# The last token tile's four expert rows summed on VectorE alone, behind the closing of tile 6

### What does this kernel compute?

```python
y = lax.map(expert_block, ...)            # act @ w2[e] + b2[e]
y = y.reshape(n_rows, D) * row_w[:, None]
out = jax.ops.segment_sum(y, row_tok, num_segments=n_tok)   # 4 rows for each of 1024 tokens
# reference(): y is the result of moe_ffn, which the lines above end
x = x + ga2 * rmsnorm(y, g_post_ffn[layer])
```

### What was edited?

For tiles 0 to 6 nothing changes but the order at the end. For tile 7, TensorE writes the bias product alone and stops; ScalarE makes no diagonals for it; VectorE adds all four rows, 2 and 3 first. VectorE's order at the end is add(6), finish(5), finish(6), add(7), finish(7), where it was add(6), finish(5), add(7), finish(6), finish(7).

```diff
+        LAST = T - 1
+        by_bias = sem("by_bias")
...
                 for n in range(2):
-                    pe.matmul(bank(n), byT[:, t, :], bias[:, cols(n)], start=True, stop=False)
+                    last = pe.matmul(bank(n), byT[:, t, :], bias[:, cols(n)], start=True, stop=(t == LAST))
+                if t == LAST:
+                    last.then_inc(by_bias, 1)
+                    break
...
-                if 2 <= t + 1 < T:
+                if 2 <= t + 1 < LAST:
                     diagonals(t + 1)
-                act.wait_ge(row_taken, ON_PE * (t + 1))
+                act.wait_ge(row_taken, ON_PE * (t + 1) if t < LAST else ON_PE * LAST + TOPK)
...
             def add(t):
                 s = t % 2
-                dve.wait_ge(row_summed, (TOPK - ON_PE) * (t + 1))
-                for k in range(ON_PE):
+                if t < LAST:
+                    dve.wait_ge(row_summed, (TOPK - ON_PE) * (t + 1))
+                else:
+                    dve.wait_ge(by_bias, 1)
+                sofar = ps[:, 2 + 2 * (t % 3):4 + 2 * (t % 3), :].rearrange("p b n -> p (b n)")
+                for n, k in enumerate(range(ON_PE) if t < LAST else (*LATER, *range(ON_PE))):
                     dve.wait_ge(row_loaded[s][k], 16 * (t // 2 + 1))
-                    sofar = acc[:, s, :] if k else ps[:, 2 + 2 * (t % 3):4 + 2 * (t % 3), :].rearrange("p b n -> p (b n)")
                     dve.scalar_tensor_tensor(acc[:, s, :], yg[:, s, k, :], weights[:, t, k:k + 1], sofar, ALU.mult, ALU.add).then_inc(row_taken, 1)
-                    dve.wait_ge(row_taken, ON_PE * t + k + 1)
+                    dve.wait_ge(row_taken, ON_PE * t + n + 1)
+                    sofar = acc[:, s, :]
...
             for t in range(T):
-                if t + 1 < T:
+                if t + 1 < LAST:
                     add(t + 1)
                 finish(t)
+                if t + 1 == LAST:
+                    add(LAST)
```

### What did one profiled run look like?

The page is one execution under the profiler, slowest core; times in us unless marked ns, Lnnn a source line. Parts: engine busy times, 40 slices in busy tenths (PEclk is TensorE's granted clock), DMA queues, the critical chain, the costliest instruction groups (busy, mean ns, idle before and its releaser), DMA issues. The chain is left out here.

```text
span 2648.2 us, 37218 instructions
## 1 busy us (share of the span) xinstructions
PE 2492.9 (94%) x12218; PEld 1961.3 (74%) x12218; DVE 1896.4 (72%) x2591; ACT 1497.5 (57%) x1835; POOL 387.6 (15%) x297
## 2 busy tenths in 40 slices
PE   7999989999969659999999999999999999999987
PEld 2466559999957547787877777788888888888862
DVE  2550437777756578888888888877778868777866
ACT  3210036666653256767677776766656656656752
POOL 1000011313112110102020210102102111210210
PEclk8999999999988779999999999999999999999998
DMA  9651043333233179989898989979778878878888
GB/s 352 145 151 64 0 119 83 87 89 87 64 140 127 62 279 320 347 308 369 309 360 307 362 316 349 325 266 337 275 266 314 300 243 324 308 251 300 329 309 317
DMA packets 296055, 639.53 MB, mean 241 GB/s; under 512 B 12146, under 2 KB 13394, under 8 KB 295810
## 3 DMA queue, kind: packets, MB, share of 16 engines
q1 hardware_dynamic: 277970, 571.29, 62.6%
q0 software_dynamic: 18000, 67.13, 7.1%
HBM read 599.69 MB, written 44.65 MB: 243 GB/s over the span
## 5 line engine op out<-in xcount | busy, mean ns | idle before, releaser
L1768 DVE TENSOR_TENSOR w_lo_x<-wring,w_hi_x 128x2048 fp32r<-128x2048 f32 x444 | 1008.7, 2285 | 53.3 <-ACT w_hi_x L1609 25.4
L1609 ACT ACTIVATE w_hi_x<-wring 128x2048 fp32r<-128x2048 f32 x444 | 843.0, 1911 | 50.2 <-DMA wring<-in_w_mlp 48.6
L1980 PE MATMUL psum<-w_hi_x,x_hi_x 128*128 128x512 f32 x992 | 417.0, 420 | 10.3 <-DVE w_lo_x L1768 10.3
L1982 PE MATMUL psum<-w_hi_x,x_lo_x 128*128 128x512 f32 x992 | 388.4, 392 | 0.0
L1981 PE MATMUL psum<-w_lo_x,x_hi_x 128*128 128x512 f32 x992 | 387.8, 391 | 0.0
L1977 PE MATMUL psum<-w_hi_x,x_both_x 128*128 128x512 f32 x640 | 270.8, 423 | 0.0
L1978 PE MATMUL psum<-w_lo_x,x_both_x 128*128 128x512 f32 x640 | 250.8, 392 | 0.0
L1572 POOL TENSOR_TENSOR poolgate_x<-poolgate_x 128x1 f32<-128x1 f32 x61 | 63.8, 1047 | 1261.3 <-DVE y_x L1813 832.5
L1980 PEld LDWEIGHTS psum<-w_hi_x,x_hi_x 128*128 128x128 f32 x992 | 188.5, 190 | 45.7 <-DVE w_lo_x L1768 12.6
L1982 PEld LDWEIGHTS psum<-w_hi_x,x_lo_x 128*128 128x128 f32 x992 | 186.8, 188 | 41.6
L1981 PEld LDWEIGHTS psum<-w_lo_x,x_hi_x 128*128 128x128 f32 x992 | 187.6, 189 | 36.3
(11 more groups left out here) (325 smaller groups left out, 3952.0 us busy)
## 6 DMA issues: line engine op xcount, KB each, us to landing
wring<-in_w_mlp SPq DMA_DIRECT2D x444, 1024.0 KB, 6.7
bias<-bias_d SPq DMA_DIRECT2D x32, 640.0 KB, 7.7
late<-in_w_ada SPq DMA_DIRECT2D x32, 512.0 KB, 4.0
yg<-y_d SPq DMA_DIRECT2D x32, 512.0 KB, 7.3
ring<-in_w_ada SPq DMA_DIRECT2D x4, 2048.0 KB, 8.5
ring<-in_w_in SPq DMA_DIRECT2D x4, 2048.0 KB, 9.9
ring<-in_w_out SPq DMA_DIRECT2D x2, 2048.0 KB
mix_d<-o SPq DMA_DIRECT2D x16, 256.0 KB, 2.0
```

The lines of the kernel that those rows point to most:

```text
L1609: act.activation(w_hi[:, u % HI, k, :], ring[:, u % RING, k, :], ACT.Copy).then_inc(hi_done, 1)
L1768: dve.tensor_tensor(w_lo[:, u % LO, k, :], ring[:, u % RING, k, :], w_hi[:, u % HI, k, :].bitcast(F32), ALU.subtract).then_inc(lo_done, 1)
L1980: pe.matmul(bank, hi[:, k, :], w_hi[:, u % HI, k, :], start=(not biased and k == 0), stop=False)
L1982: last = pe.matmul(bank, lo[:, k, :], w_hi[:, u % HI, k, :], start=False, stop=(k == KD - 1))
```

### What were the times without the change?

| | us |
|---|---|
| three runs | 2657.28, 2651.50, 2647.61 |
| median | 2651.5 |
| span of the profiled execution | 2648.2 |
| last stage, from its first instruction (2581.94) to the end of the span | 66.3 |
| VectorE idle before its first sum of tile 7 | 2.51 |
| last closing operation on VectorE ends | 2643.9 |

### What did the forecast say?

The prediction took VectorE's work in the last twenty microseconds as the bound: 1.7 us later from rearranged work plus 1.2 us of store wait, +2.9 us in sum, giving 2654 us, range 2649 to 2659.

### Did it help?

The changed kernel took 2653.93 us in the median of 22 runs (2647.91 to 2661.45) against 2650.96 us for the kernel before (22 runs): the medians stand 3.0 us apart. The profiled execution has a span of 2654.5 us (its own time 2656.58) against 2648.2.

A forecast was written before the change was run, and what follows sets the result against it.

The forecast's parts named there:

- VectorE's last chain: After tile 5's closing: closing of tile 6, four sums, ScalarE's work, closing of tile 7, 12.25 us before the store wait.
- idle stretch: VectorE's wait after tile 5's closing for TensorE's last products of tile 7: 2.51 us, to be filled by tile 6's closing.
- the sums: VectorE's additions of tile 7's expert rows: two more at 1.28 us each, four taking 5.25 us.
- ScalarE's part: Squares and root for tile 7, hidden behind tile 6's closing before, uncovered by the change: 1.5 us.
- the reciprocal of tile 6: In tile 6's closing on VectorE, counted with gaps inside the closing's 2.75 us, with no separate size.
- +1.7 us without the store: End of VectorE's work at 2645.6 us, 1.7 us later than before, ahead of adding the store wait.
- The store: Tile 6's closing waits for tile 4's store, issued at 2627.83 and landing after 6.9 us: 1.2 us more.
- the loads of tile 7: Loads of tile 7's rows, claimed to be issued early enough not to matter; no time added.

### Why the prediction held

The prediction was 2654 us: a sum on VectorE alone that came to 2.9 us over 2651.5 us, the median of three runs of the kernel before. The measured time was 2653.93 us, 3.0 us over the 2650.96 of the kernel before, and the mechanism is the one named: the change puts more work and waits onto VectorE's last chain than the idle stretch there can hide. From the end of tile 5's closing to the end of the last closing, that chain took 10.55 us before and 13.06 us after.

**The idle stretch was read rightly.** VectorE waited 2.51 us for TensorE's last products ahead of the sums of tile 7. Nothing else in the last 10.55 us before the end of its work was idle, so 2.5 us is all that any rearrangement of VectorE's order could hide. The prediction did not ask what made the stretch, and the trace of the kernel before shows it:

```profile
2624.23 3.67 PE L2086 MATMUL psum<-yg,diag 128*128 128x512 f32 x8 [0.20 <-DMA yg<-y_d]
...
2630.48 5.31 PE L2086 MATMUL psum<-yg,diag 128*128 128x512 f32 x8 [0.67 <-DMA yg<-y_d]
```

TensorE waited 0.67 us for a loaded row of tile 7, then took 5.31 us for its eight products where those of tile 6 had taken 3.67. Its granted clock was 0.50 (1.2 GHz) from 2630.48 to 2632.50, right behind that wait, and had been 1.00 (2.4 GHz) through the products of tile 6. The row and the slower products make 2.3 of the 2.5 us.

**The main cause: the stretch was spent twice.** With the four sums on VectorE but the closing of tile 6 left where it was, the last chain took 10.60 us, as long as before: the two extra sums (2.6 us) fill the stretch exactly. With the closing of tile 6 moved ahead but TensorE still summing two rows, it took 11.24 us: the closing fills the stretch, but uncovers ScalarE's squares and root (1.61 us) and a wait for a store (1.75 us). Each alone costs 0.05 and 0.7 us there. Both together took 13.06 us in one trace and 14.05 in another, 2.5 and 3.5 us more than before. The times bear this out where they are sharp enough: two builds with all four sums on VectorE, timed together, took 2655.59 us with the closing of tile 6 ahead of the sums and 2652.14 us with it behind them, 3.45 us apart, and 3.50 us apart in their traces.

**The size of each term.** In the first trace of the change, from the end of tile 5's closing: the idle 2.51 us became a gap of 1.01 us up to the main operation of tile 6's closing (-1.5), the sums, up to the start of what follows them, grew from 2.64 to 5.27 (+2.6), ScalarE's part came out (+1.6), and the reciprocal of tile 6 went into the gap (-0.2): +2.5 us. The prediction had +1.7 us without the store, from the same terms; with a third output buffer, used by tile 6 so that it needn't wait for the store, the chain took 12.16 us, 1.6 over the kernel before.

**The store was the least sure term.** The closing of tile 6 must wait until the store of tile 4 has left its buffer. The prediction put this wait at 1.2 us, by a median landing of 6.9 us over all tiles, while tile 4's own took 7.2 us in that trace. The wait was 0.93 us in the first trace of the change, 1.92 in the second and 1.75 with the order alone changed. The store took 7.0 to 7.3 us in these three traces; what changed was when VectorE came to wait. Counted from the issue of that store the change ended after 19.45 and 19.33 us, the kernel before after 16.04 and 15.76, the third buffer after 17.41. Counted so, the change costs 3.5 us, of which the store is 2.0; what VectorE lost ahead of the wait in the first trace only made the wait shorter. The prediction's agreement to 0.1 us in the median is thus partly luck: the wait for the store differed by 1.0 us between two traces, and a second set of 12 runs gave 2655.59 us, 0.15 to 0.36% over the kernel before.

**What was left out.** The prediction took the loads of tile 7 to be early enough not to matter. That held: three sums in a row took 3.93 us with no wait among them. For tile 6 it would not always have held: its second sum waited 0.59 us for its row in the first trace of the change; the edit doesn't touch that.

The Trainium skill, "VectorE: DVE Perf Modes", section "The TRN2 errata — SBUF-src ops pay a fixed extra latency per instruction", gives (N + 151)/0.96 ns for an fp32 tensor_tensor addition of N columns; the estimate from it for 1024 columns is 1224 ns. The trace agrees: the last operation of a closing took 1224 ns. "DMA: Bandwidth & Descriptors" of the Trainium skill, section "Anatomy of one DMA — SWDGE (gpsimd) path", fits 2.0 us plus the bytes over 436 GB/s to a transfer issued by GpSimd; the estimate from it for a 512 KB store is 3.2 us, by which tile 4's store would have landed ahead of the wait. The trace comes near it for the last stores alone (2.9 us); tile 4's took 6.9 to 7.3 us in all eight traces, and the measurement decides.

**What stays open.** With the four sums on VectorE and its order left as before, the kernel took 0.12 and 0.09% more time in two tries (by medians 1.9 us each), while its traces end as soon after the store of tile 4 as those of the kernel before; an unchanged copy of the kernel before read 0.05% in the second try. The change may hold as much that its last chain doesn't explain: in the second set it stood 5.3 us above the kernel before by medians and 4.4 us above the unchanged copy, of which the chain shows 3.5. These runs don't show whether a new build is slower elsewhere, so the 3.0 us of the medians can't be put down to the chain to the last microsecond.

### What carries over to other kernels?

An engine's idle stretch is a budget that can be spent once: when two edits each fit into it, price them together. Ask also what made the stretch (here a loaded row that came 0.67 us late and products that began at half the granted clock). Before moving a closing operation ahead, look at what its old place hid (here another engine's 1.6 us) and which buffer it will wait for at the new one (here a store that takes 7 us). For an effect of 3 us in 2650, read the trace from an event ahead of the change to the end, and choose that event ahead of every wait that the change adds.

### What did the runs show of the hardware that was not expected?

A store of 512 KB issued by GpSimd landed after 6.9 to 7.3 us for tile 4 in all eight traces, and after 2.9 us for the last two tiles of the kernel before; the traces show loads of rows in flight in the first case and none in the second, but no run varied that alone. Eight products of expert rows took TensorE 3.67 to 3.70 us at a granted clock of 1.00, and in the kernel before 5.31 us for tile 7 and 5.75 us for the first tile, each with a granted clock of 0.50 at its beginning.

The start of the last stage wandered from 2578.3 to 2584.2 us over eight traces, twice the effect of the change, while the chain of the unchanged tail repeated to 0.04 us.
